# Input projections: the weight splits of the unit after next go ahead of the swap and the rope; last norm: ACT copies all output tiles out of PSUM between its shifts

**Profiler page.** One profiled execution on the slowest core, in us unless ns is written; L12 is line 12 of the kernel. 1 busy time (PEld: TensorE's weight loads), 2 busy tenths in 40 slices (PEclk: granted clock), 3 DMA queues, 4 the chain that ended last, 5 costly groups with the idle time before them and its releaser, 6 DMA issues. The chain is left out here.

```text
span 1671.3 us, 31662 instructions
## 1 busy us (share of the span) xinstructions
PE 1543.9 (92%) x12527; PEld 1444.3 (86%) x12529; DVE 765.9 (46%) x1496; ACT 609.9 (36%) x1218; POOL 321.3 (19%) x406
## 2 busy tenths in 40 slices
PE   6999497999999999999997799987899999999997
PEld 6999366999999999998996667664889999999996
DVE  4479573443333323443456566765343333323344
ACT  3532372342222222234456566654242222222122
POOL 2700441420000001221304154430340000000220
PEclk9999598899999999989998799997889999999997
DMA  5532002223333333322643140003213233333221
GB/s 154 149 86 71 2 2 71 81 63 88 88 88 88 88 105 87 87 50 77 160 105 77 57 151 2 2 16 113 76 51 89 87 87 88 88 97 93 83 67 54
DMA packets 246634, 132.46 MB, mean 79 GB/s; under 512 B 41588, under 2 KB 244456, under 8 KB 246344
## 3 DMA queue, kind: packets, MB, share of 16 engines
q1 hardware_dynamic: 242728, 124.37, 26.2%
q0 software_dynamic: 3808, 6.77, 1.4%
HBM read 124.81 MB, written 10.43 MB: 81 GB/s over the span
## 5 line engine op out<-in xcount | busy, mean ns | idle before, releaser
L222 PE MATMUL ps<-x_hi,w_hi 128*128 128x272 f32 x2224 | 466.0, 291 | 14.5 <-DVE w_lo L239 7.7
L226 PE MATMUL ps<-x_hi,w_lo 128*128 128x272 f32 x2224 | 462.9, 290 | 0.0
L224 PE MATMUL ps<-x_lo,w_hi 128*128 128x272 f32 x2224 | 461.0, 289 | 0.0
L232 ACT ACTIVATE w_hi<-w_raw 128x1024 fp32r<-128x1024 f32 (+1 forms) x179 | 199.5, 1115 | 569.8 <-PE ps L226 560.8
L239 DVE TENSOR_TENSOR w_lo<-w_raw,w_hi 128x1024 fp32r<-128x1024 f32 (+1 forms) x167 | 223.7, 1339 | 345.7 <-ACT w_hi L232 345.7
L222 PEld LDWEIGHTS ps<-x_hi,w_hi 128*128 128x128 f32 x2224 | 352.5, 190 | 19.7 <-issue 7.2
L224 PEld LDWEIGHTS ps<-x_lo,w_hi 128*128 128x128 f32 x2224 | 352.1, 190 | 0.0
L226 PEld LDWEIGHTS ps<-x_hi,w_lo 128*128 128x128 f32 x2224 | 349.8, 190 | 0.0
L222 PE MATMUL ps<-h_hi,w_hi 128*128 128x272 f32 x704 | 145.9, 288 | 0.0
L226 PE MATMUL ps<-h_hi,w_lo 128*128 128x272 f32 x704 | 145.7, 288 | 0.0
L224 PE MATMUL ps<-h_lo,w_hi 128*128 128x272 f32 x704 | 145.2, 288 | 0.0
(11 more groups left out here) (441 smaller groups left out, 2103.1 us busy)
## 6 DMA issues: line engine op xcount, KB each, us to landing
w_raw<-in_ffn_w_gate SPq DMA_DIRECT2D x44, 512.0 KB, 3.7
w_raw<-in_ffn_w_up SPq DMA_DIRECT2D x44, 512.0 KB, 3.7
w_raw<-in_ffn_w_down SPq DMA_DIRECT2D x32, 704.0 KB, 4.2
w_raw<-in_ab_w_in SPq DMA_DIRECT2D x17, 512.0 KB, 4.1
w_raw<-in_c_w_in SPq DMA_DIRECT2D x13, 512.0 KB, 3.9
w_raw<-in_c_w_in SPq DMA_DIRECT2D x16, 256.0 KB, 3.2
w_raw<-in_c_w_out SPq DMA_DIRECT2D x32, 128.0 KB, 2.7
w_raw<-in_ab_w_in SPq DMA_DIRECT2D x10, 256.0 KB, 3.7
```

Source lines behind the costliest of these rows:

```text
L222: pe.matmul(out, c.w_hi[:, slot, k, :], x_hi[:, k0 + k, cols], start=first, stop=False)
L224: pe.matmul(out, c.w_hi[:, slot, k, :], x_lo[:, k0 + k, cols], start=False, stop=False)
L226: last = pe.matmul(out, c.w_lo[:, slot, k, :], x_hi[:, k0 + k, cols], start=False, stop=end)
L232: return act.activation(c.w_hi[:, slot, 0:kt, :], c.w_raw[:, slot, 0:kt, :], ACT.Copy, scale=scale)
```

**Timings so far.**

| what | value |
|---|---|
| time, median of 3 runs | 1672.92 us (1669.81 to 1675.24) |
| the profiled execution: its own time, its span | 1673.08 us, 1671.3 us |
| granted PE clock of the profiled execution, mean | 0.944 |
| PE, DVE, ACT, POOL busy | 92%, 46%, 36%, 19% |
| L222 PE matmul, 128x272 | mean 291 ns |
| L232 ACT split `w_hi`, 128x1024 | mean 1115 ns |
| L239 DVE split `w_lo`, 128x1024 | mean 1339 ns |
| L766 ACT quarter copy of a swap, out of PSUM, 32x544 | mean 616 ns |
| L1134 DVE copy of a prompt tile, 128x512 | 0.69 us |
| L1141 ACT copy of a sample tile, 32x128 | 0.27 us |

**Reference program.**

```python
q, k, v, iq, ik, iw, gate_b, gate_c, h = jnp.split(x @ w_in, AB_SPLITS, axis=-1)   # layer 0
q, kc, vc, ks, vs, kw, vw, g = jnp.split(x @ w_in, C_SPLITS, axis=-1)              # layer 1
...
x1, x2 = xf[..., :half], xf[..., half:]          # rope of q, k, iq, ik / q, kc, ks, kw
return jnp.concatenate([x1 * cos - x2 * sin, x2 * cos + x1 * sin], -1)
...
xp = layernorm(ALPHA * xp + swiglu(...), ln2_g[layer], ln2_b[layer])   # last: y_prompt
xs = layernorm(ALPHA * xs + swiglu(...), ln2_g[layer], ln2_b[layer])   # last: y_sample
```

**Modification.** Three edits. In the projection turn, ACT and DVE do index work and row copies first, then the split of unit n + 2, then the swap and the rope of unit n; before, the split of unit n + 1 stood first in turn n, behind the swap and the rope of turn n - 1. The copy of the layernorm parameters on DVE and PE's wait for it move behind the first split. In the last stage ACT copies the prompt tile of k - 1 out of PSUM as well as its sample tile, right after shift k; before, DVE copied the prompt tiles and ACT the sample tiles, both behind their eight norm steps.

```diff
@@ Load
         pe.transpose(self.c.ps[:, bank, 0:64], self.ln_nat[:, :], ...).then_inc(self.ln_t, 1)
+
+    def wait_late(self, pe):
         pe.wait_ge(self.ln_e, 1)
@@ Norm.act
-    def act(self, act, split=None):
+    def act(self, act, split=None, behind=None):
...
                 shift(c.xT[:, k, :], k).then_inc(self.done, 1)
+                if behind:
+                    behind(k - 1)
@@ stage_in_proj, ACT
                 for n in range(len(slabs)):
-                    if 2 <= n + 1 < len(slabs):
-                        hi(n + 1)
                     if index:
                         index.act(act, n)
                     rows.act(act, n, n_units)
+                    if n + 2 < len(slabs):
+                        hi(n + 2)
                     act.wait_ge(unit_used, n + 1)
@@ stage_in_proj, DVE
-                start.dve_late(dve, 6)
                 for n in range(len(slabs)):
-                    if 2 <= n + 1 < len(slabs):
-                        lo(n + 1)
                     if index:
                         index.dve(dve, n)
                     rows.dve(dve, n, n_units)
+                    if n + 2 < len(slabs):
+                        lo(n + 2)
+                    if n == 0:
+                        start.dve_late(dve, 6)
                     if is_rope[n]:
@@ stage_in_proj, PE
+                    if n == 3:
+                        start.wait_late(pe)
@@ stage_store
                 start.dve(dve)
-                for k in range(KT):
-                    dve.wait_ge(turned, k + 1)
-                    dve.tensor_copy(y[:, 0:NB, ...], c.ps[:, 2 * (k % 2), :]...).then_inc(evac, 1)
...
-                start.act(act)
-                for k in range(KT):
+                def evacuate(k):
+                    if k < 0:
+                        return
                     act.wait_ge(turned, k + 1)
+                    act.activation(y[:, 0:NB, ...], c.ps[:, 2 * (k % 2), :]..., ACT.Copy).then_inc(evac, 1)
                     act.activation(y[0:TS, NB, ...], c.ps[0:TS, 2 * (k % 2) + 1, 0:P], ACT.Copy).then_inc(evac_s, 1)
+
+                start.act(act, behind=evacuate)
+                evacuate(KT - 1)
```

More of the change, by code:

```diff
@@ L498, with wait_late @@
     dve_late = pe_late
+    def wait_late(self, eng):
+        pass
     def pe(self, pe):
@@ L1131, in _ @@
                 start.dve(dve)
-                for k in range(KT):
-                    dve.wait_ge(turned, k + 1)
-                    dve.tensor_copy(y[:, 0:NB, k * P:(k + 1) * P], c.ps[:, 2 * (k % 2), :].rearrange("p (b n) -> p b n", b=NB)).then_inc(evac, 1)
             @blk.scalar
             def _(act):
-                start.act(act)
-                for k in range(KT):
+                def evacuate(k):
+                    if k < 0:
+                        return
                     act.wait_ge(turned, k + 1)
+                    act.activation(y[:, 0:NB, k * P:(k + 1) * P], c.ps[:, 2 * (k % 2), :].rearrange("p (b n) -> p b n", b=NB), ACT.Copy).then_inc(evac, 1)
                     act.activation(y[0:TS, NB, k * P:(k + 1) * P], c.ps[0:TS, 2 * (k % 2) + 1, 0:P], ACT.Copy).then_inc(evac_s, 1)
+                start.act(act, behind=evacuate)
+                evacuate(KT - 1)
             @blk.sync
```

**Effect.** The kernel now needs 1.0% less time.

The changed kernel takes 1656.04 us (median of 4 runs, 1654.04 to 1659.42) against 1673.9 us before (4 runs): ratio 0.990, 95% interval 0.9883 to 0.9916, so 14 to 20 us less. The spans of the two profiled executions differ by 16.8 us (1671.3 and 1654.5).

The account below looks back on a forecast made before the run. The prediction took PE as the bound in both projections. Projections 10 us plus last stage 2 us made 12 us at best, about 11 likeliest, giving 1662.0 us, range 1657.5 to 1667.5.

Parts of the forecast that it names:

- the term for the last stage: Last stage: eight ACT turns of 1.6 to 1.7 us and the last copy end near 1665.9, not 1667.98; gives 2 us.
- PE waits once in each projection for the split: Both projections, unit 2: PE waits 3.8 and 3.9 us; split first leaves some 0.3 us, gaining 3.5 us in each.
- The slow k-steps: Both projections, behind the gap at unit 2: unit took 7.6 us, not 6.0; 1.5 us of clock gained in each.
- The two projections' 10 us: Both projections: 3.5 us of wait plus 1.5 us of clock in each, 10 us; 8.5 if a slow stretch stays.
- Elsewhere the order changes nothing: Other projection units: swap and rope end about 1.1 us later, with a unit of slack left; nothing expected.
- The strongest way to the other side: 23 rope units: swap and rope 1.1 us later make PE wait, 25 us against 11 gained, 1687 us; slower 0.03.
- The sum: Whole kernel: projections 10 us plus last stage 2 us, 12 us at best, about 11 as the likeliest.

**Why the prediction was wrong in its size and right in its mechanism.**

The forecast was 1662.0 us, from 1657.5 to 1667.5; the kernel took 1656.04 us. The step that failed is the term for the last stage, 2 us forecast and 5 us measured in the trace. The main cause of the measured outcome is the projections' new order: alone it gave 10.4 us of the 17 to 18, most of it PE's wait for a weight split in each projection, and the last stage alone gave 4.6 us.

- *PE waits once in each projection for the split (into two rounded parts) of unit 2, the third weight block, because the swap and the rope of unit 0 stand before it; with the split first about 3.5 us of wait goes, twice.* Right: the waits fell from 7.7 to 0.8 us.
- *The slow k-steps (matmul groups) behind the wait cost another 1.5 us in each projection, and the clock will hold.* Right, shown twice: the granted clock over the 12 us at the unit is 1.00 instead of 0.86 in the changed kernel, and with PE's wait filled by matmuls of unused results in the old kernel, the clock was 1.00 too and unit 2 took 6.2 us instead of 7.6 though it started later. "TensorE: Matmul & The Clock Gate" of the Trainium skill, section "What's actually happening", says that the throttled state is the default and activity releases it; these runs agree, with 0.86 behind the wait and 1.00 without it. The two projections' 10 us became 10.4 in the run with the new order alone; in the two traces the waits and the clock give 9.9, and the row transposes of layer 0 give 0.4 that was not forecast.
- *Elsewhere the order changes nothing.* Right in its outcome, wrong as a reading of what was needed: with only unit 2's split moved, unit 3 waited for its own, behind two swaps in one stretch of 5.0 us, and PE started it 1.0 and 1.1 us late. With the splits of units 2 and 3 moved, no such wait was left, and no later unit showed one. The old trace did not show the second wait, since the first one covered it.
- *The last stage gains 2 us, since ACT's turn is a shift, a prompt copy and a sample copy of 1.6 to 1.7 us, and eight of them and the last copy end 14.7 us after the first shift.* This is the step that failed. The mechanism held, but the term was mis-sized in two ways. Eight turns of 1.6 to 1.7 us are 12.8 to 13.6 us and already hold all eight copies, and the forecast put the last copy behind them once more: its 14.7 us are 1.1 to 1.9 us too long by its own terms. The other 1.1 to 1.9 us come from sizing the turn by adding the durations of instructions that overlap. A turn took 1.27 to 1.32 us where ACT ran without a break (up to 1.5 us where it waited for a transpose), and the last copy ended 11.7 us after the first shift began, against 16.8 before. That is 5 us, 3 more than forecast; the kernel before with this edit alone took 1668.54 us, 4.6 us less. "ScalarE: Activation LUTs", section "What ACT_TABLE_LOAD costs", of the Trainium skill gives such instructions a fixed part and says that neighbours overlap by about 93 ns; its figures make an estimate of 1.36 us for this turn. The trace comes near: neighbours overlapped by 0.06 to 0.11 us, and the sample copy added 0.16 us to the turn, not its 0.27.
- *Interleaving* was not sized apart from the engine. With DVE making the prompt copies between its norm steps, its turn was 1.93 us and the last copy ended 14.5 us after the first shift. So 2.3 us of the last stage's 5 come from starting the copies early, and 2.8 us from giving them to ACT, whose turn stays at 1.3 us with them.
- *The strongest way to the other side*, PE waiting for rows or banks in each of 23 rope units (the trace has 22), did not occur: no wait of PE in either projection is new by more than 0.2 us.
- The sum was also taken down from 12 to 11 us with no row behind it. With 10 us and 5 us it would have come to about 1658 us. The two measured parts add to 15 us; the changed kernel is 17 to 18 us below the times before. The 2 to 3 us between lie within the intervals of the three ratios and are not attributed; between the two traces 1.4 us is drift in stages that were not changed.

**What to carry to other kernels.**

When an engine serves two others, put first what the bound engine waits for next, and look at the start of a stage: two units finished together leave two evacuations in a row, and removing the first wait uncovers the next. Size a chain of short instructions on one engine by start to start in a trace, not by adding durations. Of the 5 us that each late split cost here, 3.5 us were the wait and 1.5 us the matmuls at half clock behind it, while waits of 0.8 and 0.9 us left the clock at 1.00; so read the time of the unit behind a wait as well.

**What was not expected of the hardware.**

A wait of 3.8 to 3.9 us was followed by matmuls at half clock in both projections, although PE had run nearly without a break before it. In layer 1 the granted clock of the kernel before was 0.50 from 766.0 to 768.6 us, the level of 1.2 GHz, and a pair of matmuls followed the last after 0.45 us instead of 0.25:

```profile
766.87 0.66 PE L226 MATMUL ps<-x_hi,w_lo 128*128 128x272 f32 x2
767.32 0.66 PE L222 MATMUL ps<-x_hi,w_hi 128*128 128x272 f32 x2
```

A plain float32 matmul of 128x272 ran as two instructions and took 0.45 us at a granted clock of 1.00, against 0.125 us from start to start for the rounded float32 that the projections use. In stages that the change leaves alone, starts of the same instructions moved against each other by up to 2.6 us between the two profiles.
